# Four small experts beside the large one in a mixture-of-experts layer, and another order of the group's last slots

## What was changed

Rank 3, the fourth largest of the seven, moves from the loop to the group as a fourth small expert: the group has 210 slots, and the loop at least two passes in place of three. Up to 6 small slots in a row stand between two slots of the large expert. At the end of the group, all small slots now precede the large expert's last one, in which the second tile of tokens is worked through first; TensorE's sum for the last small expert comes behind it. The number of loop passes is read ahead of the group, ScalarE no longer waits for that sum before the loop, and in each pass its fourth split comes ahead of the copy of the last expert's output. The diff, without the tables of rows and the clearing that follow from the new numbers:

```diff
@@ -52,17 +52,18 @@
 FCH = 512
 NCH = FE // FCH
 JOB_SLOTS = NCH * 6
-EXTRA = 3
-COL_RANK = [NE - 1, 0, 0, 4, 5, 6, 1, 2, 3]
-COL_BIG, COL_SMALL, COL_LOOP = 1, 3, 6
+EXTRA = 4
+COL_RANK = [NE - 1, 0, 0, 3, 4, 5, 6, 1, 2]
+COL_BIG, COL_SMALL, COL_LOOP = 1, 3, 7
 NCOL = len(COL_RANK) + EXTRA
 SMALL = 64
-NSMALL = 3
-LOOP_MIN, LOOP_MAX = 4, 4 + EXTRA
+NSMALL = 4
+NOTHER = NE - 2 - NSMALL
+LOOP_MIN, LOOP_MAX = 1 + NOTHER, 1 + NOTHER + EXTRA
 G_SLOTS = (1 + NSMALL) * JOB_SLOTS
 NQ = FF // 256
 NMOD = NM // 2
@@ -145,7 +146,7 @@
     small += [("S", "w2", NSMALL * NCH - 1, 0), ("S", "w2", NSMALL * NCH - 1, 1)]
     slots = []
     for ch in range(NCH):
-        behind = [3, 1 if ch == 0 else 3, 1, 5, 3, 3] if ch < NCH - 1 else [3, 3, 6, 6, 0, 2]
+        behind = [3, 1 if ch == 0 else 3, 6, 6, 3, 3] if ch < NCH - 1 else [6, 6, 6, 6, 2, 0]
         for (kind, half), n in zip([("w1", 0), ("w1", 1), ("w3", 0), ("w3", 1), ("w2", 0), ("w2", 1)], behind):
             slots.append(("B", kind, ch, half))
             slots += small[:n]
@@ -180,21 +181,32 @@
     return AT["S", "w2", NCH * j + NCH - 1, 1]
-PLACES_C = 16
+def lag(c):
+    return 1 if c == LAST_C else 2
+def half_order(ch):
+    return (1, 0) if ch == NCH - 1 else (0, 1)
+PLACES_C = 22
 CS, BS = range(NSMALL * NCH), range(NCH)
-GROUP_PE = steps_at(*[(s_at(c), ("sT", c)) for c in CS], *[(s_at(NCH * j - 1), ("rows", j)) for j in (1, 2)],
-                    *[(b_at(ch), ("bT", ch)) for ch in BS], *[(sum_at(j) + 3, ("sum", j)) for j in range(2)],
-                    (s_at(PLACES_C), ("places", 0)), (AT["B", "w2", NCH - 1, 1], ("next", 0)),
-                    (sum_at(2), ("sum", 2)))
+GROUP_PE = steps_at(*[(s_at(c), ("sT", c)) for c in CS], *[(s_at(NCH * j - 1), ("rows", j)) for j in range(1, NSMALL)],
+                    *[(b_at(ch), ("bT", ch)) for ch in BS], *[(sum_at(j) + 3, ("sum", j)) for j in range(NSMALL - 1)],
+                    (s_at(PLACES_C), ("places", 0)), (sum_at(NSMALL - 1), ("next", 0)),
+                    (G_SLOTS, ("sum", NSMALL - 1)))
 GROUP_ACT = steps_at((2, ("y0", 0)),
                      *[(AT["S", "w1", c, 1] + 2, ("s1", c)) for c in CS], *[(AT["S", "w3", c, 1] + 2, ("s3", c)) for c in CS],
-                     *[(s_at(c) + 2, ("silu", c)) for c in CS], *[(s_at(NCH * j - 1) + 2, ("rows", j)) for j in (1, 2)],
-                     *[(s_at(c) + 3, ("hi", c)) for c in CS],
+                     *[(s_at(c) + lag(c), ("silu", c)) for c in CS], *[(s_at(NCH * j - 1) + 2, ("rows", j)) for j in range(1, NSMALL)],
+                     *[(s_at(c) + lag(c) + 1, ("hi", c)) for c in CS],
                      *[(AT["B", "w1", ch, 1] + 2, ("bsilu", ch)) for ch in BS], *[(b_at(ch) + 2, ("bhi", ch)) for ch in BS],
-                     *[(sum_at(j) + 2, ("raw", j)) for j in range(2)], *[(sum_at(j) + 5, ("sum", j)) for j in range(2)],
-                     (G_SLOTS, ("next", 0)), (G_SLOTS, ("raw", 2)))
-GROUP_DVE = steps_at(*[(s_at(c) + 2, ("act", c)) for c in CS], *[(s_at(NCH * j - 1) + 2, ("rows", j)) for j in (1, 2)],
-                     *[(s_at(c) + 3, ("lo", c)) for c in CS],
+                     *[(sum_at(j) + 2, ("raw", j)) for j in range(NSMALL - 1)],
+                     *[(sum_at(j) + 5, ("sum", j)) for j in range(NSMALL - 1)],
+                     (G_SLOTS, ("next", 0)), (G_SLOTS, ("raw", NSMALL - 1)))
+GROUP_DVE = steps_at(*[(s_at(c) + lag(c), ("act", c)) for c in CS], *[(s_at(NCH * j - 1) + 2, ("rows", j)) for j in range(1, NSMALL)],
+                     *[(s_at(c) + lag(c) + 1, ("lo", c)) for c in CS],
                      *[(AT["B", "w3", ch, 1] + 2, ("bact", ch)) for ch in BS], *[(b_at(ch) + 2, ("blo", ch)) for ch in BS],
                      *[(AT["B", "w2", ch, 1] + 2, ("bsum", ch)) for ch in BS],
                      (14, ("gates", 0)), (50, ("back", 0)),
@@ -826,8 +840,8 @@
                     serve_blocks(l, ("post_mix", "post_ffn")[i])
-            cleared = [(k * P, P) for k in [0] + list(range(COL_LOOP + 3, NCOL + 1))]
-            cleared += [((COL_SMALL + j + 1) * P + SMALL, P - SMALL) for j in range(2)]
+            cleared = [(k * P, P) for k in [0] + list(range(COL_LOOP + NOTHER, NCOL + 1))]
+            cleared += [((COL_SMALL + j + 1) * P + SMALL, P - SMALL) for j in range(NSMALL - 1)]
             pool.wait_ge(y_zero, 1)
             for row, n in cleared:
                 pool.dma_start(y_rows[row:row + n, :], y_moe[0:n, 0, :]).then_inc(rows_cleared, 16)
@@ -844,7 +858,7 @@
             pool.dma_start(y_rows[P:2 * P, :], y_e[:]).then_inc(y_kept, 16)
             pool.wait_ge(y_kept, 16)
             nc.gpsimd.drain().then_inc(y_free, 1)
-            for j in range(2):
+            for j in range(NSMALL - 1):
                 row = (COL_SMALL + j + 1) * P
                 pool.wait_ge(ssum_out, j + 1)
                 pool.dma_start(y_rows[row:row + SMALL, :], s_sum[0:SMALL, :]).then_inc(g_kept, 16)
@@ -856,7 +870,7 @@
             for t in range(TT):
                 row = (COL_BIG + t + 1) * P
-                pool.wait_ge(b_out, TT * (NCH - 1) + t + 1)
+                pool.wait_ge(b_out, TT * NCH)
                 pool.dma_start(y_rows[row:row + P, :], b_sum[:, t, :]).then_inc(g_kept, 16)
             pool.wait_ge(routed, 1)
             n_jobs = pool.value_load(njob[0:1, 0:1], min_val=LOOP_MIN, max_val=LOOP_MAX)
@@ -1116,10 +1130,12 @@
                 if not first:
                     for i in range(3):
                         split(i)
-                    act.wait_ge(st_used, ahead(job) + ND)
+                split(3)
+                if not first:
+                    act.wait_ge(st_used, ahead(job) + (ND + 1))
                     act.wait_ge(y_free, job + 1)
                     nc.scalar.copy(y_e[:], pair(YB)).then_inc(ye_out, 1)
-                split(3)
                 silu(0)
                 for ch in range(1, NCH + 1):
                     o = 4 if ch == 1 else 6 * ch - 2
@@ -1201,9 +1219,6 @@
                     elif step == "next":
                         gathered_hi(1, [SGATE, SUP])
-            act.wait_ge(routed, 1)
-            n_jobs = act.value_load(njob[0:1, 0:1], min_val=LOOP_MIN, max_val=LOOP_MAX)
-            act.wait_ge(ssum_done, NSMALL)
             with act.Fori(1, n_jobs) as job:
                 expert(job, False)
@@ -1782,6 +1797,8 @@
                             gathered_lo(job + 1)
             expert(0, True)
+            dve.wait_ge(routed, 1)
+            n_jobs = dve.value_load(njob[0:1, 0:1], min_val=LOOP_MIN, max_val=LOOP_MAX)
             for g in range(G_SLOTS):
                 n = GN + g
@@ -1812,8 +1829,8 @@
                             nc.vector.tensor_tensor(a_lo[:, t], ps[:, t, :].rearrange("p (k n) -> p k n", k=4),
                                                     raw(a_hi[:, t]), ALU.subtract).then_inc(b_tl, 1)
                     elif step == "bsum":
-                        for t in range(TT):
-                            if t == 0:
+                        for n_half, t in enumerate(half_order(c)):
+                            if n_half == 0:
                                 dve.wait_ge(b_done, c + 1)
                             else:
                                 dve.wait_ge(st_used, GD + AT["B", "w2", c, 1] + 1)
@@ -1833,8 +1850,6 @@
                     elif step == "next":
                         gathered_lo(1, [SGATE, SUP])
-            dve.wait_ge(routed, 1)
-            n_jobs = dve.value_load(njob[0:1, 0:1], min_val=LOOP_MIN, max_val=LOOP_MAX)
             with dve.Fori(1, n_jobs) as job:
                 expert(job, False)
@@ -2300,7 +2317,7 @@
                                 s = slice(half * 512, (half + 1) * 512)
                                 last = product(ps[:, 2 - 2 * t + half, :], (a_hi[:, t, kk, :], a_lo[:, t, kk, :]),
                                                (wh[:, k, s], wl[:, k, s]), kk == 0, kk == 3)
-                        if h and t == 0:
+                        if h and t == half_order(c)[0]:
                             last.then_inc(b_done, 1)
                 elif kind != "w2":
                     if kind == "w1" and h == 0:
@@ -2358,8 +2375,6 @@
                         gather(1, [SGATE, SUP])
             pe.wait_ge(b_out, TT * NCH)
-            pe.wait_ge(routed, 1)
-            n_jobs = pe.value_load(njob[0:1, 0:1], min_val=LOOP_MIN, max_val=LOOP_MAX)
             with pe.Fori(1, n_jobs) as job:
                 expert(job)
```

More of the change, by code:

```diff
@@ L518, in build @@
         posj, mskj, gatej = (m(n, [P, TT, NCOL + 1]) for n in ("posj", "mskj", "gatej"))
-        pose, gate, gmsk = (m(n, [P, TT, NE]) for n in ("pose", "gate", "gmsk"))
+        pose, gate = (m(n, [P, TT, NE]) for n in ("pose", "gate"))
+        gmsk = drow
         selT = m("selT", [P, TT, P])
         cnts, over, ranki, rank, far = (m(n, [P, NE]) for n in ("cnts", "over", "ranki", "rank", "far"))
-        key, place, cap, few, base, step1, step4, step7 = (m(n, [P, NE]) for n in (
-            "key", "place", "cap", "few", "base", "step1", "step4", "step7"))
```

(23 more changed lines are left out.)

## The computation

```python
def swiglu(h, w1, w3, w2):
    return (jax.nn.silu(h @ w1) * (h @ w3)) @ w2

def moe_swiglu(h, w_router, w1, w3, w2):
    logits = (xt @ w_router).astype(jnp.float32)        # xt: 256 x 1024
    top_logits, top_idx = lax.top_k(logits, TOP_K)      # 2 of 8
    gates = jax.nn.softmax(top_logits, axis=-1)
    ...
    # each expert: its own tokens only; w1, w3: 1024 x 3584, w2: 3584 x 1024
    yb = lax.map(expert_block, (xb, block_expert)).reshape(p_len, d)
    return jax.ops.segment_sum(yb * gate_buf[:, None], tok_buf, num_segments=n)
```

## Where the time went without the edit

| | |
|---|---|
| median of 3 runs | 1801.97 us |
| the profiled execution | 1791.78 us, span 1790.1 us |
| TensorE (PE) busy | 1686.4 us, 94% |
| VectorE (DVE) busy | 1400.4 us, 78% |
| ScalarE (ACT) busy | 1011.1 us, 56% |
| weight loads of the experts | 336 of 1 MB |
| mean rate of all transfers | 281 GB/s |

### Profiler output for the unedited kernel

The page is one execution under the profiler, slowest core; times in us unless marked ns, Lnnn a source line. Parts: engine busy times, 40 slices in busy tenths (PEclk is TensorE's granted clock), DMA queues, the critical chain, the costliest instruction groups (busy, mean ns, idle before and its releaser), DMA issues.

```text
span 1790.1 us, 23711 instructions
## 1 busy us (share of the span) xinstructions
PE 1686.4 (94%) x8929; PEld 1396.9 (78%) x8929; DVE 1400.4 (78%) x1439; ACT 1011.1 (56%) x953; POOL 65.5 (4%) x85
## 2 busy tenths in 40 slices
PE   5999979999999898999999999999999899999996
PEld 5988869999898877778777777776777688788875
DVE  4887777888788765997688777877887788888877
ACT  1544533333454445675666666666666667767664
POOL 1000100000100011000000000000000010010120
PEclk9998999999999898999999999999999999999999
DMA  9455657888545564997898898988899899999993
GB/s 309 151 174 158 232 165 232 271 285 272 189 158 171 188 213 166 357 356 269 314 338 322 296 333 314 341 319 313 326 327 348 298 367 375 360 378 362 359 390 154
DMA packets 270282, 503.62 MB, mean 281 GB/s; under 512 B 12630, under 2 KB 113256, under 8 KB 270184
## 3 DMA queue, kind: packets, MB, share of 16 engines
q1 hardware_dynamic: 262736, 489.72, 78.0%
q0 software_dynamic: 3056, 11.01, 1.8%
q10 hardware_dynamic: 4392, 1.57, 0.4%
HBM read 493.36 MB, written 8.91 MB: 281 GB/s over the span
## 4 chain that ended last, share of the span: by engine, by line
issue 42%; PE 40%; DVE 9%; ACT 4%; POOL 2%; DVEq 1%; ACTq 1%; POOLq 1%; DMA 0%
PE ps L1883 10%; PE ps L1885 9%; PE ps L1884 9%; DVE lo_ring L1789 5%; PE ps L2212 4%; PE ps L2211 4%; DVE lo_ring L1535 2%; ACT stage_hi L1151 2%; PE ps L2338 2%; ACT stage_hi L1085 1%; DVE xn L1824 1%; POOL rstd L814 1%; PE ps L2175 1%; POOL y_back L878 0%; POOL rstd L805 0%
## 5 line engine op out<-in xcount | busy, mean ns | idle before, releaser
L1789 DVE TENSOR_TENSOR lo_ring<-weight_ring,stage_hi 128x2048 fp32r<-128x2048 f32 x168 | 379.1, 2288 | 88.8 <-ACT stage_hi L1151 88.3
L1535 DVE TENSOR_TENSOR lo_ring<-weight_ring,stage_hi 128x2048 fp32r<-128x2048 f32 x168 | 378.2, 2288 | 61.7 <-ACT stage_hi L1085 61.1
L1085 ACT CAST stage_hi<-weight_ring 128x2048 fp32r<-128x2048 f32 x168 | 314.2, 1912 | 61.8 <-DMA weight_ring<-in_moe_w_dram 56.6
L1151 ACT CAST stage_hi<-weight_ring 128x2048 fp32r<-128x2048 f32 x168 | 314.4, 1911 | 5.7 <-DMA weight_ring<-in_moe_w_dram 5.7
L1883 PE MATMUL ps<-h_hi,stage_hi 128*128 128x256 f32 x800 | 233.2, 292 | 8.1 <-DVE h_lo L1248 6.3
L1883 PE MATMUL ps<-stage_hi,xe_hi 128*128 128x512 f32 x560 | 227.3, 406 | 10.2 <-DVE lo_ring L1535 8.8
L1285 DVE TENSOR_TENSOR lo_ring<-weight_ring,stage_hi 128x2048 fp32r<-128x2048 f32 x81 | 184.9, 2292 | 64.7 <-ACT stage_hi L950 57.3
L1884 PE MATMUL ps<-h_lo,stage_hi 128*128 128x256 f32 x800 | 229.6, 287 | 0.0
L1885 PE MATMUL ps<-h_hi,lo_ring 128*128 128x256 f32 x800 | 229.4, 287 | 0.0
L1884 PE MATMUL ps<-lo_ring,xe_hi 128*128 128x512 f32 x560 | 221.3, 395 | 0.0
L1885 PE MATMUL ps<-stage_hi,xe_lo 128*128 128x512 f32 x560 | 221.2, 395 | 0.0
(11 more groups left out here) (379 smaller groups left out, 2565.5 us busy)
## 6 DMA issues: line engine op xcount, KB each, us to landing
weight_ring<-in_moe_w_dram SPq DMA_DIRECT2D x336, 1024.0 KB, 6.9
weight_ring<-in_w_mod_dram SPq DMA_DIRECT2D x48, 1024.0 KB, 6.1
weight_ring<-in_w_in_dram SPq DMA_DIRECT2D x36, 1024.0 KB, 5.5
weight_ring<-in_ffn_w_dram SPq DMA_DIRECT2D x33, 1024.0 KB, 5.7
weight_ring<-in_w_out_dram SPq DMA_DIRECT2D x12, 1024.0 KB, 5.0
moe_rows<-y_moe POOLq DMA_DIRECT2D x5, 512.0 KB, 4.8
moe_rows<-y_e POOLq DMA_DIRECT2D x4, 512.0 KB, 8.2
x_tok<-in_x_dram SPq DMA_DIRECT2D x1, 1024.0 KB, 10.9
```

Source lines behind the costliest of these rows:

```text
L1085: nc.scalar.copy(jst_hi[i % JSTAGES][:], ring[:, n % RING, :]).then_inc(hi_ready, 1)
L1151: nc.scalar.copy(jst_hi[g % JSTAGES][:], ring[:, n % RING, :]).then_inc(hi_ready, 1)
L1535: nc.vector.tensor_tensor(ring_lo[:, n % RING, :], ring[:, n % RING, :], raw(jst_hi[i % JSTAGES][:]), ALU.subtract).then_inc(lo_ready, 1)
L1789: nc.vector.tensor_tensor(ring_lo[:, n % RING, :], ring[:, n % RING, :], raw(jst_hi[g % JSTAGES][:]), ALU.subtract).then_inc(lo_ready, 1)
```

## Expected

TensorE was taken to set the pace in group and loop. From 1802 us, moving the expert saves 21 us (123.6 less 103) and the group's new end 4 us, giving 1777 us, range 1764 to 1793.

## On the chip

New time over old: 0.9942, so faster.

The changed kernel takes 1792.61 us, the median of 8 runs (1782.14 to 1795.45), against 1801.73 us (1798.7 to 1804.3, 8 runs) before: a ratio of 0.9942, with a 95% interval of 0.9925 to 0.9959. The gain is 9 us where 25 were forecast.

The account below looks back on a forecast made before the run.

Parts of the forecast that it names:

- the price of the fourth small expert: In the group: the moved expert costs 103 us there, against 123.6 us for the loop pass it saves.
- TensorE's work: In the group: 336 wide matmuls (80 us), folds (12 us), gathering and sum (4 us) keep TensorE busy 96 us.
- The seven folds: In the group: seven folds for the added small expert, at 1.73 us each, cost TensorE 12 us.
- Gathering and sum: In the group: gathering the added small expert's tokens and its sum cost TensorE 4 us.
- Waits of TensorE: In the group: 5 us from 14 us idle for three experts, plus 2 us where six small slots follow each other.
- the supply of weights: In runs of six small slots: loads near their limit add 2 us; if they bind, 1795 us, a lesser risk without own chance.
- The pass: In the loop: one pass fewer saves 123.6 us, from 504 wide matmuls and about 36 short ones.
- The new end of the group: Between group and loop: copy and cast hide behind the large expert's last slot, its addition and the remainder stay; saves about 4 us.
- The risk of a further pass: In the loop: fourth largest ranked expert holds over 64 tokens, a further 124 us pass runs, about 1901 us; one in ten.

## Afterwards

### Why the prediction had the direction right and the size wrong

The forecast was 1777 us, 25 us less; measured were 1792.6 us, 9 us less. The time lies at the upper edge of the range of 1764 to 1793, and the gain is less than half of what was forecast.

**The main cause.** An expert of the loop traded a pass of 122.6 us for 116.2 us in the group, so the move itself gained only 6.4 us; the shorter end added 2.9 us. As a small expert it needs two thirds of the wide matmuls (336 for 504), and two thirds of a pass would be 82 us; but folding the halves together, gathering its tokens and its sum bring TensorE's busy time to 99.6 us, and 16.6 us of new idle time in the group come on top. The busy part was foreseen but for 3.6 us; the idle part was put at 7 us.

**The step that failed: the price of the fourth small expert, set at 103 us.** Its two terms:

- TensorE's work was put at 96 us and was 99.6. The seven folds (12 us) held. Gathering and sum, put at 4 us, are 32 short matmuls more at 0.11 us, 3.5 us, and about 2 us for the sum; the last 2 us were traced to no row, and with later copies in both kernels the difference is the same (99.5 us). This is 3.6 us of the miss.
- Waits of TensorE were put at 7 us, the mean of the three small experts before (5) plus 2 us for the supply of weights, and were 16.6 us. This is 9.6 us of the miss, the largest part. A mean was the wrong price. Idle time depends on what stands around a small slot, and the fourth expert could only be placed where large slots had separated the small ones: chunks of six small slots with no large slot inside (two each of w1, w3 and w2) went from 2 to 16, and cost 1.2 to 1.8 us each.

**What those waits are.** The forecast saw the supply of weights as what would bind in the runs of six small slots, and named 1795 us for the case that it did. The time came close to that, but by luck: in the changed kernel no wait of TensorE in the group could be followed back to weights that had not arrived. The traces show another chain first: ScalarE copies a small expert's product out of PSUM before it may cast the next slot, so it is tied to within two slots of TensorE. Copy (0.6 us), cast (1.9) and VectorE's remainder (2.3) take 4.8 us, and two small slots last 3.7. With the copies put one slot later and nothing else touched, the changed kernel took 1781.3 us, 11 us less, and the group 653.1 us in place of 665.7; put one slot earlier, the kernel took 1998 us in one run. The same later copies in the kernel before saved 5.5 to 6.3 us (the group 7.3 us shorter in the trace whose granted clock stayed at 1.00). The fourth expert thus made about 5 us of this cost, half of the 9.6 us.

The other half is read from the traces, and no run isolated it. With later copies in both kernels the fourth expert still brings 11.4 us of idle time (24.9 against 13.5), where 7 were forecast. What stands out are seven waits, 8.6 us together, behind VectorE's remainder of the large expert's activations; with three small experts there is one, of 1.2 us. With the later copies VectorE works in most of them without a pause from the large expert's w3 product on, for 11.4 us in the one looked at: its own load is the next limit where six small slots follow each other. ScalarE's own wait for weights rises to 68.6 us when it may run ahead, but at most 3.2 us of TensorE's waits go back to it, so the supply made little of this.

**The rest of the sum.** The pass was priced at 123.6 us, the mean distance between the copies that end two passes; the loop shrank by 122.6, as its slow start is paid once whatever the number of passes (before, the first pass took 124.5 us and the second 122.6). The new end of the group was priced at 4 us and gave 2.9 by the trace; with the old end put back the kernel took 1795.8 us, 3.2 us more. This mechanism was right: the copy and the cast hide behind the large expert's last slot, VectorE's last work stays. One piece of that work was put at nothing: the remainder of the next expert's tokens, 1.28 us, which now stands between the large expert's last addition and the remainder of the weights. The four misses together, 3.6 + 9.6 + 1.0 + 1.1 us, make up the 15 to 16 us by which the forecast was too good.

**The risk of a further pass did not come.** After the change there are 336 weight loads and two copies to `y_e` in the loop, as many as two passes make; so the fourth largest of the seven ranked experts fits its 64 columns.

### What to carry to other kernels

Price work that is moved beside other work by the places where it will stand, not by the mean of what is there: list the stretches whose neighbours change, and compare the chain between engines (here copy, cast, remainder: 4.8 us) with the work that the consumer has in hand there (two small slots: 3.7 us). Where an engine both prepares weights and drains results, its order of work sets how far ahead it can be; one place more in that order gave more here (11 us) than the whole change (9 us). A finer grain eats such a lead, so look at the lead again after each change of grain.

### What the runs showed of the hardware

A short stop of TensorE can cost more than its length. In the 4.7 us between group and loop of the changed kernel it did the last small expert's sum (four matmuls, 1.93 us) and then stood idle for 2.85 us. Behind that the matmuls start 0.43 us apart in place of 0.23, and the granted clock of the stretch is 0.61, so most of it ran at 1.2 and not 2.4 GHz:

```profile
1517.00:1521.20 4.20, 1.35 (x5) 0.18 (x3) 4.20 (x5) 2.71 (x2) 1.13 (x2) 1.00 0.79 269
1521.20:1525.60 4.40, 4.40 (x12) 3.48 (x13) 4.40 (x3) 0.00 (x0) 0.00 (x0) 0.61 0.55 223
1525.60:1560.00 34.40, 34.13 (x151) 27.36 (x150) 27.53 (x17) 23.33 (x17) 0.00 (x0) 1.00 0.97 343
```

Twelve matmuls take 4.4 us that would take 12 x 0.23 = 2.8 us, so about 1.6 us are lost on top of the stop. The waits of 1.1 to 1.6 us inside the group did no such thing: the granted clock of the group is 1.00. The Trainium skill, "TensorE: Matmul & The Clock Gate", section "Wait — 56ns, not 53.3ns?", has matmuls of 512 columns start 426.7 ns apart at 1.2 GHz, with which the 0.43 us agree, and 215.7 ns apart at 2.4 GHz; here, with a weight load for each, it is 0.23 us at the full clock, and the measurement decides.
